# Decode attention of a hybrid decoder step: the order of page and rope-key loads, and the new tokens' attention moved ahead of the first scores

## The chip, the cores and the metric

The kernel runs on one core of one Trainium2 chip. The metric is device time in microseconds of one execution, median of several runs. Times inside the program are from one profiled execution, in us from the start of its span.

## What is computed

One inference step of a two-layer decoder trunk: an attention layer (MLA, latent attention with a paged cache), then a recurrent layer (RG-LRU). There are 1024 prompt tokens and 8 decode sequences of 8 new tokens each. The change lies in the attention of the decode sequences over their cached past (64 pages of 128 tokens per sequence) and over their own new tokens:

```python
def attend_sample(q_lat, q_pe, ckv_past, kpe_past, ckv_new, kpe_new):
    s_past = mla_scores(q_lat, q_pe, ckv_past, kpe_past)
    s_new = mla_scores(q_lat, q_pe, ckv_new, kpe_new)
    ...
    p = jax.nn.softmax(jnp.concatenate([s_past, s_new], axis=-1), axis=-1)
    ...
    return (jnp.einsum('bhtl,blc->bthc', p_past.astype(ckv_past.dtype), ckv_past)
            + jnp.einsum('bhtl,blc->bthc', p_new.astype(ckv_new.dtype), ckv_new))
```

A cached token has a latent of 256 values (`cache_ckv`) and a rotated rope key of 64 values (`cache_kpe`). Both are gathered through `page_table`.

## The kernel before

The program is a row of stages with a barrier between them: modulation, input projection, `latents`, `prompt_attention`, `decode_attention`, output projection, and the same for the second layer. In each stage every engine (SP and POOL issue DMAs, ACT, DVE, PE) has its own instruction list, which it works off in order; semaphores tie the lists together.

`latents` also turns the page table into row indices: `page_parts` for the rope keys, and `half_parts` (lines 569 to 571), two indices for each of these, since the latent pages are loaded in two halves.

`decode_attention` walks over 16 steps (`STEPS`): 4 pairs of sequences, each with 4 groups of 16 pages. A step x has these pieces.

- **Loads (POOL, indirect DMAs).** `load_ckv(x, half)` (line 1021) gathers half of the step's latent pages for both sequences, two DMAs of 1 MB; three buffers (`SLOTS`), so from step 3 on it waits for `v_quad`, that is for the values of step x-3 to have read that half. `load_rope_keys` (line 949) gathers the rope keys of both sequences, two DMAs of 0.5 MB, into two buffers; it waits until DVE has turned the rope keys of step x-2 (`kt_set`). The key loads of steps 0 and 1 are issued at the end of `prompt_attention`.
- **Turned keys (DVE).** `turn_keys(n)` (line 1106) transposes, for n = 5x + cp, one of five chunks of the step's keys for both sequences: cp = 0 is the rope keys, cp = 1 to 4 are the latents. A ring of 4 (`RING`) chunks; PE frees a chunk with `kt_used`.
- **Scores (PE).** `scores(x)` (line 1200): 160 matmuls over the five chunks.
- **Maximum and exponentials.** `maximum(x)` on DVE (lines 1115 to 1119) gives the running maximum, `exp(x)` on ACT (lines 1062, 1067) the probabilities `d_prob`.
- **Turn and values (PE).** `turn(x, q)` (line 1210) transposes a quarter of the probabilities, ACT copies it out (line 1075), `values(x, q)` (line 1223) multiplies it with the latent pages. `accumulate(x)` on DVE (lines 1127, 1129) adds the result to `o_acc`.

PE's order in a step is turn(x,0), turn(x,1), scores(x+1), turn(x,2), turn(x,3), values(x,0 to 3). DVE's order is:

```python
for x in range(STEPS):
    turn_keys(CPS * x + RING)
    if x + 1 < STEPS:
        turn_keys(CPS * (x + 1))
    maximum(x)
    ...
    (turn_keys of chunks 1 to 3 of step x + 1)
    if x:
        accumulate(x - 1)
```

The new tokens' part has its own small chain: scores (PE, lines 1175, 1179), mask, maximum and scale (DVE, lines 1143 to 1148), four exponentials (ACT, line 1050), transposes (PE, line 1237), a copy (ACT, line 1053), values (PE, line 1244) and a copy to `o_acc` (DVE, line 1156). Before, PE does its second half between scores(0) and turn(0,0), and `exp(0)` waits for it (`new_v`).

Besides, SP copies the queries of pairs 2 and 3 (`copy_queries`, lines 936 and 940) when pair 0 and pair 1 have been scored.

Of the kernel before, what the change touches and what calls it, by code (L numbers as in the profile page):

```python
# [21 lines left out]
F32, F32R, BF16, I32 = mybir.dt.float32, mybir.dt.float32r, mybir.dt.bfloat16, mybir.dt.int32  # L22
ds = bass.ds

P = 128
D = 1024
KC = D // P
NP, NB, NTOK = 1024, 8, 8
# [5 lines left out]
QL, KVL = 512, 256  # L34
# [5 lines left out]
GROUPS = PAGES // GP  # L40
# [458 lines left out]
def latents(nc, bank, io, k, u_T, a, outs):  # L499
# [3 lines left out]
    with ExitStack() as ctx:  # L503
        sb = lambda n, shape, dt=F32: ctx.enter_context(nc.sbuf_tensor(n, shape, dt))
        sem = k["semaphore"]
# [15 lines left out]
        with nc.Block() as block:  # L521
# [34 lines left out]
            @block.vector  # L556
            def _(dve):
                own = Chain(dve, own_d)


                dve.wait_ge(pages_in, 16)
                dve.tensor_copy(page_f[:], page_rows[:]).then_inc(pages_d, 1)
                dve.wait_ge(pages_p, 1)
                dve.tensor_copy(page_T[:], bank[0:GP, 7, 0:NB * GROUPS]).then_inc(pages_d, 1)
                dve.wait_ge(pages_p, 2)
                dve.tensor_scalar(a["parts"][:].rearrange("p (b g s) -> p b s g", s=2, g=GROUPS),
                                  bank[:, 7, 0:NB * GROUPS].rearrange("p (b s g) -> p b s g", s=2, g=GROUPS),
                                  float(PPP), k["part_of_page"][:], ALU.mult, ALU.add).then_inc(pages_d, 1)
                dve.wait_ge(pages_d, 3)
                for half in range(2):  # L570
                    dve.tensor_scalar(a["halves"][:, half, :], a["parts"][:], 2.0, float(half), ALU.mult, ALU.add).then_inc(pages_d, 1)
                def mean(g):
                    dve.wait_ge(sum_done, g + 1)
                    dve.tensor_scalar(rows4(rstd[:, g, :]), quarters(bank[:, 4 * g:4 * g + 4, :]), 1.0 / groups[g][3], EPS,
                                      ALU.mult, ALU.add).then_inc(ms_done, 1)

                def normalise(g):
                    c0, nch, gain, _ = groups[g]
                    dve.wait_ge(std_done, g + 1)
                    own.step(dve.reciprocal(rstd[:, g, :], rstd[:, g, :]))  # L580
                    for c in range(nch):
                        dve.scalar_tensor_tensor(u_T[:, c0 + c, :], u_T[:, c0 + c, :], k["feat"][:, gain + c:gain + c + 1],
                                                 rstd[:, g, :], ALU.mult, ALU.mult).then_inc(normed, 1)

                mean(0)
                normalise(0)
                mean(1)

                dve.wait_ge(table_in, 32)
                dve.wait_ge(sum_done, 3)  # L590
                own.done(dve.tensor_tensor(rows4(kpe_part[:]), quarters(bank[:, 0:4, :]), rows4(a["cos"][:]), ALU.mult))
                dve.wait_ge(sum_done, 4)
                own.done(dve.tensor_tensor(rows4(kpe[:]), quarters(bank[:, 4:8, :]), rows4(a["sin"][:]), ALU.mult))
                own.wait()
                dve.tensor_tensor(kpe[:], kpe[:], kpe_part[:], ALU.add).then_inc(kpe_done, 1)
                normalise(1)
                dve.wait_ge(kpe_hi, 1)
                own.done(dve.tensor_tensor(a["kpe_ll"][:], kpe[:, 0:NP], a["kpe_hh"][:].bitcast(F32), ALU.subtract))
# [345 lines left out]
def load_rope_keys(pool, io, u_T, a, x, loaded):  # L944

    pr, g = divmod(x, GROUPS)
    for s in range(2):
        at = 2 * GROUPS * pr + 2 * g + s
        pool.indirect_dma_start(u_T[:, 8 + 2 * (x % 2) + s, 0:NP], None, io["cache_kpe"][0].rearrange("n (q j) c -> (n q) (j c)", q=PPP),  # L949
                                bass.IndirectOffsetOnAxis(a["parts"][:, at:at + 1], 0)).then_inc(loaded, 16)  # L950


def decode_attention(nc, bank, io, k, u_T, a, outs):
# [6 lines left out]
    NPAIR, SLOTS, RING, CPS = NB // 2, 3, 4, 5  # L960
    STEPS = NPAIR * GROUPS
    PT_BANK, O_BANK = 4, 6
    HALF = H * NTOK
    J = PAGE // PPP
    with ExitStack() as ctx:
# [32 lines left out]
                                    "l_done", "o_done"))  # L998
        fin_d, o_turned, o_kept, v_done, v_out = (sem("d_" + n) for n in ("fin", "o_turned", "o_kept", "v_done", "v_out"))
        w_uv = lambda c: block_of(c)  # L1000

        with nc.Block() as block:
            @block.sync
# [10 lines left out]
            @block.gpsimd  # L1014
            def _(pool):
                def load_ckv(x, half):
                    pr, g = divmod(x, GROUPS)
                    for s in range(2):
                        at = 2 * GROUPS * pr + 2 * g + s
                        rows = slice(J // 2 * half, J // 2 * half + J // 2)  # L1020
                        pool.indirect_dma_start(ckv[:, x % SLOTS, s, rows, :].rearrange("p j c -> p (j c)"), None,  # L1021
                                                io["cache_ckv"][0].rearrange("n (q h j) c -> (n q h) (j c)", q=PPP, h=2),
                                                bass.IndirectOffsetOnAxis(a["halves"][:, half, at:at + 1], 0)
                                                ).then_inc(ckv_in[x % SLOTS][s], 16)

                def load_kpe(x):
                    for s in range(2):
                        pool.wait_ge(kt_set[s], CPS * (x - 2) + 1)
                    load_rope_keys(pool, io, u_T, a, x, kpe_in[x % 2])

                for x in range(SLOTS):
                    if x == 2:
                        load_kpe(x)
                    for half in range(2):
                        load_ckv(x, half)
                for x in range(SLOTS, STEPS):
                    load_kpe(x)
                    for half in range(2):
                        pool.wait_ge(v_quad, 4 * (x - SLOTS) + 2 * half + 2)
                        load_ckv(x, half)  # L1040

            @block.scalar
            def _(act):
# [50 lines left out]
            def _(dve):  # L1094
# [42 lines left out]
                        dve.wait_ge(o_done, x + 1)  # L1137
                        dve.tensor_scalar(o_norm[:], o_acc[:, pr, :], col(LINV, x), None, ALU.mult).then_inc(fin_d, 1)

                for n in range(RING):  # L1140
                    turn_keys(n)
                dve.wait_ge(new_s, 1)
                dve.tensor_tensor(s_new, bank[:, PT_BANK, 0:NPAIR * NTOK].rearrange("p (r t) -> p r t", t=NTOK),
                                  k["mask_new"][:].unsqueeze(1).broadcast_to([P, NPAIR, NTOK]), ALU.add).then_inc(new_add, 1)
# [1 line left out]
                dve.tensor_reduce(m_new, s_new, AX.X, ALU.max).then_inc(new_m, 1)  # L1146
                dve.wait_ge(new_m, 1)
                dve.tensor_scalar(nm_new[:], m_new, -SCALE, None, ALU.mult).then_inc(new_nm, 1)
                for x in range(STEPS):
                    turn_keys(CPS * x + RING)  # L1150
                    if x + 1 < STEPS:
                        turn_keys(CPS * (x + 1))
                    maximum(x)
                    if x == 0:
                        dve.wait_ge(new_v, 1)
                        dve.tensor_copy(o_acc, bank[:, O_BANK:O_BANK + 2, :].rearrange("p a (r c) -> p (a r) c", c=KVL)).then_inc(new_o, 1)
                        dve.wait_ge(new_o, 1)
                        dve.wait_ge(new_e, NPAIR)
                    if x + 1 < STEPS:
                        for s in range(2):  # L1160
                            for cp in range(1, RING):
                                turn_keys(CPS * (x + 1) + cp, (s,))
                    if x:
                        accumulate(x - 1)
# [6 lines left out]
            def _(pe):  # L1171
                pe.wait_ge(kpe_set, 2)
                for pr in range(NPAIR):
                    out = bank[:, PT_BANK, NTOK * pr:NTOK * pr + NTOK]
                    pe.matmul(out, a["qpe"][:, pr, :], kpe_new[:, pr, :], start=True, stop=False)
                    for c in range(VC):
                        for s in range(2):
                            half, b = slice(HALF * s, HALF * s + HALF), 2 * pr + s
                            mm = pe.matmul(out[half, :], a["qlat"][:, c, b, :], u_T[:, QC + c, NP + NTOK * b:NP + NTOK * b + NTOK],
                                           start=False, stop=(c == VC - 1), tile_position=(0, HALF * s))  # L1180
                mm.then_inc(new_s, 1)

                def scores(x):
                    pr, g = divmod(x, GROUPS)
# [47 lines left out]
                    mm.then_inc(o_turned, 1)  # L1232

                scores(0)
                pe.wait_ge(new_e, NPAIR)
                for pr in range(NPAIR):
                    mm = pe.transpose(bank[0:NTOK, PT_BANK + 1, P * pr:P * pr + P], p_new[:, pr, :], k["ident"][:])
                mm.then_inc(new_t, 1)
                pe.wait_ge(new_tk, 1)
                pe.wait_ge(new_in, 16)  # L1240
                for pr in range(NPAIR):
                    for s in range(2):
                        half = slice(HALF * s, HALF * s + HALF)
                        mm = pe.matmul(bank[half, O_BANK + pr // 2, KVL * (pr % 2):KVL * (pr % 2) + KVL],
                                       p_newT[:, P * pr + HALF * s:P * pr + HALF * s + HALF], ckv_new[:, 2 * pr + s, :],
                                       start=True, stop=True, tile_position=(0, HALF * s))
                mm.then_inc(new_v, 1)

                for x in range(STEPS):
                    turn(x, 0)  # L1250
                    turn(x, 1)
# [478 lines left out]
def build(nc, io, outs):  # L1730
    with ExitStack() as ctx:
# [25 lines left out]
        with ExitStack() as mla:  # L1757
# [11 lines left out]
            a["qr"] = own("q_rows", [P, 2, 10, P])  # L1769

            a["parts"] = own("page_parts", [P, NB * GROUPS], I32)
            a["halves"] = own("half_parts", [P, 2, NB * GROUPS], I32)
            with ExitStack() as prompt:
                own = lambda n, shape, dt=F32: prompt.enter_context(nc.sbuf_tensor(n, shape, dt))
                a["kpe_hh"], a["kpe_ll"] = own("kpe_hh", [P, NP], F32R), own("kpe_ll", [P, NP], F32R)
# [93 lines left out]
```

## Time and profile before

| | |
|---|---|
| median of 3 runs | 1664.73 us (1662.68 to 1668.54) |
| profiled execution | 1668.54 us, its span 1666.8 us |
| mean granted clock of PE over the span | 0.916 |
| busy over the span | PE 84%, DVE 44%, ACT 31%, POOL 11% |
| decode stage | about 743.5 to 1061.0 us |
| key loads (line 949) | 32 DMAs |
| page loads (line 1021) | 64 DMAs |

PE is the engine for matmuls, PEld its weight loads, DVE the vector engine, ACT the scalar engine, POOL GpSimd. In a timeline row the bracket is the idle time of the engine before the instruction and what ended it. The granted clock is in parts of 2.4 GHz: 1.00, or 0.50, which is 1.2 GHz.

### The profile page before, as it was taken

The numbers are of one execution on the slowest core, as the hardware profiler recorded it, in microseconds if no ns is written. First come the engines' busy times: TensorE is split into PE (matmuls) and PEld (weight loads), VectorE is DVE, ScalarE is ACT, GpSimd is POOL, SyncE is SP. The second block draws the span as 40 slices with busy tenths as digits, with TensorE's granted clock in tenths as the row PEclk, the third lists the DMA queues.
The fourth block names the chain that finished last, engine by engine and source line by source line (L and its number), as shares of the span: only waits on it lengthen the run. The fifth ranks groups of instructions, "written<-read, shape, count | busy, mean of one in ns | idle before, by whom it ended". The sixth has DMA issues, their size and how long they took to land. (4 is left out here: it accounts for less than half of the span.)

```text
span 1666.8 us, 25746 instructions
## 1 busy us (share of the span) xinstructions
PE 1408.1 (84%) x10571; PEld 1121.4 (67%) x10571; DVE 729.1 (44%) x1001; ACT 522.6 (31%) x741; POOL 181.9 (11%) x164
## 2 busy tenths in 40 slices
PE   4669999669999998977999999799599998920897
PEld 1259999548788787863555555478499998910585
DVE  1132010344436253537888887222176312369432
ACT  3412121223424242432222222243342322471332
POOL 0010000000000000012332330012200000044112
PEclk8759999869999999998999999899899998965899
DMA  9921110021001012027788774353211111000421
GB/s 325 380 60 51 38 50 13 27 65 32 1 26 31 25 31 76 15 78 319 293 320 303 288 310 163 97 166 116 79 39 51 38 38 50 0 0 0 168 101 63
DMA packets 102799, 180.38 MB, mean 108 GB/s; under 512 B 14757, under 2 KB 68907, under 8 KB 94538
## 3 DMA queue, kind: packets, MB, share of 16 engines
q1 hardware_dynamic: 88906, 95.50, 17.9%
q0 software_dynamic: 13824, 83.89, 13.0%
q8 instruction: 51, 0.84, 0.2%
q14 instruction: 18, 0.15, 0.0%
HBM read 162.10 MB, written 14.65 MB: 106 GB/s over the span
## 5 line engine op out<-in xcount | busy, mean ns | idle before, releaser
L80 PE MATMUL bank<-in_x_hi,in_w_hi 128*128 128x272 f32 x992 | 289.9, 292 | 19.9 <-DVE in_x_lo L413 19.8
L82 PE MATMUL bank<-in_x_hi,in_w_lo 128*128 128x272 f32 x992 | 289.0, 291 | 0.0
L81 PE MATMUL bank<-in_x_lo,in_w_hi 128*128 128x272 f32 x992 | 287.6, 290 | 0.0
L80 PEld LDWEIGHTS bank<-in_x_hi,in_w_hi 128*128 128x128 f32 x992 | 188.8, 190 | 20.3 <-issue 20.0
L81 PEld LDWEIGHTS bank<-in_x_lo,in_w_hi 128*128 128x128 f32 x992 | 189.2, 191 | 0.0
L82 PEld LDWEIGHTS bank<-in_x_hi,in_w_lo 128*128 128x128 f32 x992 | 188.7, 190 | 0.0
L1106 DVE STREAM_TRANSPOSE u_T<-ckv_pages 128x1024 f32<-128x1024 f32 x128 | 148.0, 1213 | 24.4 <-PE bank L1200 13.5
L1200 PE MATMUL bank<-u_T,q_rows 32*64 32x512 f32 x2560 | 146.9, 607 | 7.8 <-DVE u_T L1106 7.8
L403 DVE TENSOR_TENSOR in_w_lo<-in_w_raw,in_w_hi 128x1024 fp32r<-128x1024 f32 x31 | 38.0, 1225 | 239.9 <-ACT in_w_hi L355 239.8
L80 PE MATMUL bank<-out_w_hi,out_g_hi 128*128 128x512 f32 (+1 forms) x288 | 114.9, 399 | 15.0 <-DVE out_w_lo L1441 15.0
L1200 PEld LDWEIGHTS bank<-u_T,q_rows 32*64 32x64 f32 x2560 | 55.9, 136 | 87.5 <-issue 87.4
L1223 PE MATMUL bank<-ckv_pages,u_T 128*64 128x256 f32 x1024 | 114.0, 381 | 0.0
L81 PE MATMUL bank<-out_w_lo,out_g_hi 128*128 128x512 f32 (+1 forms) x288 | 113.5, 394 | 0.0
L82 PE MATMUL bank<-out_w_hi,out_g_lo 128*128 128x512 f32 (+1 forms) x288 | 113.4, 394 | 0.0
L355 ACT ACTIVATE in_w_hi<-in_w_raw 128x1024 fp32r<-128x1024 f32 x31 | 32.8, 1058 | 245.3 <-PE bank L82 203.4
L1223 PEld LDWEIGHTS bank<-ckv_pages,u_T 128*64 128x64 f32 x1024 | 72.1, 137 | 37.3 <-issue 2.6
L834 PE MATMUL bank<-u_T,w_q 128*128 128x272 f32 x384 | 91.8, 400 | 3.1 <-DVE q_lo L763 3.1
L1075 ACT ACTIVATE u_T<-bank 128x512 f32<-128x512 f32 x64 | 34.9, 595 | 189.3 <-PE bank L1210 189.3
L949 POOL DMA_INDIRECT u_T<-in_cache_kpe,page_parts x32 | 30.1, 942 | 553.6 <-DMA g_mid<-u_T 536.0
L1021 POOL DMA_INDIRECT ckv_pages<-in_cache_ckv,half_parts x64 | 59.9, 936 | 255.3 <-PE bank L1223 151.4
L834 PEld LDWEIGHTS bank<-u_T,w_q 128*128 128x128 f32 x384 | 73.8, 194 | 19.9 <-DVE q_lo L763 4.8
L905 PE MATMUL bank<-p_T,v_all 128*128 128x256 f32 (+1 forms) x320 | 70.0, 366 | 7.5 <-ACT p_T L746 7.5
(254 smaller groups left out, 2311.2 us busy)
## 6 DMA issues: line engine op xcount, KB each, us to landing
u_T<-in_w_ada SPq DMA_DIRECT2D x12, 2048.0 KB, 15.1
in_w_raw<-in_r_w_in SPq DMA_DIRECT2D x16, 512.0 KB, 3.8
in_w_raw<-in_a_w_in SPq DMA_DIRECT2D x15, 512.0 KB, 4.0
x_tiles<-in_x_prompt SPq DMA_DIRECT2D x8, 512.0 KB, 11.0
g_mid<-u_T SPq DMA_DIRECT2D x4, 1024.0 KB, 4.0
out_w_raw<-in_a_w_o SPq DMA_DIRECT2D x8, 512.0 KB
u_T<-g_mid SPq DMA_DIRECT2D x8, 512.0 KB, 5.7
out_x_in<-in_x_prompt SPq DMA_DIRECT2D x8, 512.0 KB, 4.5
```

Of the source, the lines that this page charges most:

```text
L80: pe.matmul(out, w_hi, x_hi, start=start, stop=False)
L81: pe.matmul(out, w_hi, x_lo, start=False, stop=False)
L82: return pe.matmul(out, w_lo, x_hi, start=False, stop=stop)
L355: act.activation(w_hi[:, b, :, :], w_raw[:, b, :, :], ACT.Copy).then_inc(w_hi_done, 1)
L403: dve.tensor_tensor(w_lo[:, b, :, :], w_raw[:, b, :, :], w_hi[:, b, :, :].bitcast(F32), ALU.subtract).then_inc(w_lo_done, 1)
L834: mm = pe.matmul(r[:, q, 0:cols], weights(c), x[:, c, cols * q:cols * q + cols], start=(c == 0), stop=(c == nch - 1))
L905: mm = pe.matmul(bank[:, 6 + bp % 2, q], v_all[:, j, v], p_T[:, j, q], start=(j == 0), stop=(j == top))
L1021: pool.indirect_dma_start(ckv[:, x % SLOTS, s, rows, :].rearrange("p j c -> p (j c)"), None, io["cache_ckv"][0].rearrange("n (q h j) c -> ...
L1075: act.activation(probT(q), bank[:, PT_BANK + q % 2, :], ACT.Copy).then_inc(pt_sb, 1)
L1106: dve.transpose(k_T(n, s).rearrange("p (j e) -> p j e", e=ROPE), src).then_inc(kt_set[s], 1)
L1200: mm = pe.matmul(bank[half, r, :], qr[rows, pr % 2, cb, half], keys, start=(cp == 0 and hb == 0), stop=(cp == CPS - 1 and hb == 1), tile_p ...
L1223: mm = pe.matmul(out[half, :], probT(q)[:, P * j + HALF * s:P * j + HALF * s + HALF], ckv[:, x % SLOTS, s, 4 * q + j, :], start=(q == 0 an ...
```

## The change

1. The two instructions that compute `half_parts` move from DVE's list in `latents` to the start of DVE's list in `decode_attention`, and POOL waits for them (`halves_set`) before its first page load.
2. POOL's order: before, the keys of step x are issued ahead of the pages of step x, from step 2 on. After, the pages of steps 0 to 2 come first, then keys 2, pages 3, keys 3, pages 4, and so on.
3. The whole of the new tokens' part is done ahead of `scores(0)` on PE, and on DVE directly behind the turned rope keys of step 0, ahead of all other turned keys.

```diff
@@ latents, DVE
-                dve.wait_ge(pages_d, 3)
-                for half in range(2):
-                    dve.tensor_scalar(a["halves"][:, half, :], a["parts"][:], 2.0, float(half), ALU.mult, ALU.add).then_inc(pages_d, 1)
@@ decode_attention
+        halves, halves_set = sb("half_parts", [P, 2, NB * GROUPS], I32), sem("halves_set")
@@ POOL
-                def load_kpe(x):
-                    for s in range(2):
-                        pool.wait_ge(kt_set[s], CPS * (x - 2) + 1)
-                    load_rope_keys(pool, io, u_T, a, x, kpe_in[x % 2])
-
+                pool.wait_ge(halves_set, 2)
                 for x in range(SLOTS):
-                    if x == 2:
-                        load_kpe(x)
                     for half in range(2):
                         load_ckv(x, half)
-                for x in range(SLOTS, STEPS):
-                    load_kpe(x)
-                    for half in range(2):
-                        pool.wait_ge(v_quad, 4 * (x - SLOTS) + 2 * half + 2)
-                        load_ckv(x, half)
+                for x in range(STEPS - 2):
+                    for s in range(2):
+                        pool.wait_ge(kt_set[s], CPS * x + 1)
+                    load_rope_keys(pool, io, u_T, a, x + 2, kpe_in[x % 2])
+                    if x + SLOTS < STEPS:
+                        for half in range(2):
+                            pool.wait_ge(v_quad, 4 * x + 2 * half + 2)
+                            load_ckv(x + SLOTS, half)
@@ DVE
-                for n in range(RING):
-                    turn_keys(n)
+                for half in range(2):
+                    dve.tensor_scalar(halves[:, half, :], a["parts"][:], 2.0, float(half), ALU.mult, ALU.add).then_inc(halves_set, 1)
+                turn_keys(0)
                 dve.wait_ge(new_s, 1)
...
                 dve.tensor_scalar(nm_new[:], m_new, -SCALE, None, ALU.mult).then_inc(new_nm, 1)
+                dve.wait_ge(new_v, 1)
+                dve.tensor_copy(o_acc, bank[:, O_BANK:O_BANK + 2, :].rearrange("p a (r c) -> p (a r) c", c=KVL)).then_inc(new_o, 1)
+                dve.wait_ge(new_o, 1)
+                dve.wait_ge(new_e, NPAIR)
+                for n in range(1, RING):
+                    turn_keys(n)
                 for x in range(STEPS):
...
                     maximum(x)
-                    if x == 0:
-                        dve.wait_ge(new_v, 1)
-                        dve.tensor_copy(o_acc, bank[:, O_BANK:O_BANK + 2, :].rearrange("p a (r c) -> p (a r) c", c=KVL)).then_inc(new_o, 1)
-                        dve.wait_ge(new_o, 1)
-                        dve.wait_ge(new_e, NPAIR)
@@ PE: the new tokens' transposes and values, unchanged, stand ahead of scores(0) instead of behind it
                 mm.then_inc(new_s, 1)
+                pe.wait_ge(new_e, NPAIR)
+                for pr in range(NPAIR):
+                    mm = pe.transpose(bank[0:NTOK, PT_BANK + 1, P * pr:P * pr + P], p_new[:, pr, :], k["ident"][:])
+                mm.then_inc(new_t, 1)
+                pe.wait_ge(new_tk, 1)
+                pe.wait_ge(new_in, 16)
...
+                mm.then_inc(new_v, 1)
```

## Rows read from the trace of the kernel before

**Rows 1.** The page, part 1: busy time of each engine over the span.

```profile
PE 1408.1 (84%) x10571; PEld 1121.4 (67%) x10571; DVE 729.1 (44%) x1001; ACT 522.6 (31%) x741; POOL 181.9 (11%) x164
```

**Rows 2.** Table of stretches: decode stage, one period; then clock, DMA share, GB/s.

```profile
743.50:1061.00 317.50, 304.15 (x3940) 166.00 (x3940) 236.87 (x253) 74.29 (x127) 86.15 (x92) 0.96 0.70 267
...
812.36:830.23 17.87, 17.87 (x242) 9.67 (x241) 14.53 (x16) 4.41 (x7) 5.61 (x6) 1.00 0.82 302
```

**Rows 3.** Timeline of one period: start, length, engine, line, idle before.

```profile
812.36 1.09 PE L1210 MATMUL bank<-c_ident,d_prob 128*128 128x128 f32 x8
...
813.38 8.84 PE L1200 MATMUL bank<-u_T,q_rows 32*64 32x512 f32 x160
...
817.76 2.33 DVE L1106 STREAM_TRANSPOSE u_T<-u_T 128x1024 f32<-128x1024 f32 x2
...
822.33 2.29 DVE L1115 TENSOR_REDUCE d_run<-bank 128x1 f32<-128x2048 f32 x1 [2.24 <-PE bank L1200]
...
824.92 6.88 DVE L1106 STREAM_TRANSPOSE u_T<-ckv_pages 128x1024 f32<-128x1024 f32 x6
...
827.09 0.19 ACT L1067 ACTIVATION_READ_ACCUMULATOR d_prob<-bank,d_run 128x1 f32 x1
```

**Rows 4.** Timeline of POOL's issues in the decode stage.

```profile
769.59 0.94 POOL L949 DMA_INDIRECT u_T<-in_cache_kpe,page_parts  x1 [8.37 <-DVE u_T L1106]
...
797.32 0.94 POOL L949 DMA_INDIRECT u_T<-in_cache_kpe,page_parts  x1 [0.30 <-issue]
...
809.26 0.94 POOL L1021 DMA_INDIRECT ckv_pages<-in_cache_ckv,half_parts  x1 [9.76 <-PE bank L1223]
...
812.71 0.94 POOL L1021 DMA_INDIRECT ckv_pages<-in_cache_ckv,half_parts  x1 [1.27 <-PE bank L1223]
...
816.43 0.93 POOL L949 DMA_INDIRECT u_T<-in_cache_kpe,page_parts  x1 [0.30 <-issue]
```

**Rows 5.** Line 949, issue to landing: all 32; pairs at 833.1 and 904.8.

```profile
DMA to landing us min/median/max: 9.1/10.0/16.4
...
DMA to landing us min/median/max: 11.4/12.0/12.6
...
DMA to landing us min/median/max: 11.2/11.7/12.2
```

**Rows 6.** PE after waits: timeline rows, and one row of the table of stretches.

```profile
39.31 1.09 PE L245 MATMUL bank<-c_ident,x_normed 128*128 128x128 f32 x8 [2.50 <-ACT x_normed L176]
...
773.97 1.97 PE L1210 MATMUL bank<-c_ident,d_prob 128*128 128x128 f32 x8 [2.16 <-ACT d_prob L1067]
...
774.00:779.40 5.40, 5.40 (x48) 2.74 (x56) 5.40 (x6) 1.20 (x2) 0.00 (x0) 0.50 1.01 419
...
1556.79 0.50 PE L80 MATMUL bank<-out_w_hi,out_g_hi 128*128 128x512 f32 x1 [2.63 <-DVE out_w_lo L1441]
...
1557.87 0.63 PE L81 MATMUL bank<-out_w_lo,out_g_hi 128*128 128x512 f32 x1
...
1560.86 0.54 PE L82 MATMUL bank<-out_w_hi,out_g_lo 128*128 128x512 f32 x1
```

**Rows 7.** Timeline of the decode stage's start.

```profile
744.13 0.93 POOL L1021 DMA_INDIRECT ckv_pages<-in_cache_ckv,half_parts  x1 [90.05 <-POOLq L1744]
...
755.53 1.25 DVE L1106 STREAM_TRANSPOSE u_T<-ckv_pages 128x1024 f32<-128x1024 f32 x1 [9.66 <-DMA ckv_pages<-in_cache_ckv,half_parts]
...
763.69 0.15 DVE L1143 TENSOR_TENSOR u_T<-bank,c_mask_new 128x32 f32<-128x32 f32 x1
...
764.30 0.30 ACT L1050 ACTIVATE u_T<-u_T,nm_new 128x8 f32<-128x8 f32 x1 [20.34 <-DVE nm_new L1148]
...
769.87 1.94 PE L1244 MATMUL bank<-d_prob,u_T 8*64 8x256 f32 x16 [0.68 <-ACT u_T L1053]
...
771.47 0.29 ACT L1062 ACTIVATE d_run<-d_stat,d_run 128x1 f32<-128x1 f32 x1 [1.65 <-DVE d_run L1119]
...
771.86 1.23 DVE L1156 COPY u_T<-bank 128x1024 f32<-128x1024 f32 x1 [0.43 <-PE bank L1244]
```

More of the change, by code:

```diff
@@ L1022, in load_ckv @@
                                                 io["cache_ckv"][0].rearrange("n (q h j) c -> (n q h) (j c)", q=PPP, h=2),
-                                                bass.IndirectOffsetOnAxis(a["halves"][:, half, at:at + 1], 0)
+                                                bass.IndirectOffsetOnAxis(halves[:, half, at:at + 1], 0)
                                                 ).then_inc(ckv_in[x % SLOTS][s], 16)
-                def load_kpe(x):
-                    for s in range(2):
-                        pool.wait_ge(kt_set[s], CPS * (x - 2) + 1)
-                    load_rope_keys(pool, io, u_T, a, x, kpe_in[x % 2])
+                pool.wait_ge(halves_set, 2)
                 for x in range(SLOTS):
-                    if x == 2:
-                        load_kpe(x)
                     for half in range(2):
                         load_ckv(x, half)
-                for x in range(SLOTS, STEPS):
-                    load_kpe(x)
-                    for half in range(2):
-                        pool.wait_ge(v_quad, 4 * (x - SLOTS) + 2 * half + 2)
-                        load_ckv(x, half)
+                for x in range(STEPS - 2):
[6 more added lines that the diff above has]
+                            load_ckv(x + SLOTS, half)
             @block.scalar
@@ L1181, in _ @@
                 mm.then_inc(new_s, 1)
+                pe.wait_ge(new_e, NPAIR)
[4 more added lines that the diff above has]
+                pe.wait_ge(new_in, 16)
+                for pr in range(NPAIR):
+                    for s in range(2):
+                        half = slice(HALF * s, HALF * s + HALF)
+                        mm = pe.matmul(bank[half, O_BANK + pr // 2, KVL * (pr % 2):KVL * (pr % 2) + KVL],
+                                       p_newT[:, P * pr + HALF * s:P * pr + HALF * s + HALF], ckv_new[:, 2 * pr + s, :],
+                                       start=True, stop=True, tile_position=(0, HALF * s))
+                mm.then_inc(new_v, 1)
                 def scores(x):
@@ L1234, in _ @@
                 scores(0)
[L1235 to L1247, printed above, removed]
                 for x in range(STEPS):
@@ L1771, in build @@
             a["parts"] = own("page_parts", [P, NB * GROUPS], I32)
-            a["halves"] = own("half_parts", [P, 2, NB * GROUPS], I32)
             with ExitStack() as prompt:
```

## The prediction

> **What bounds the kernel now.** I read the page first: PE is busy 84% of the span, DVE 44% [rows 1]. The change touches the decode attention and two small instructions ahead of it, so the next view is a table of stretches. The decode stage lasts from 743.5 to 1061.0 us, and PE is busy 304.15 of those 317.5 us [rows 2]. From its second step on it is a train of equal periods: in one of them, 812.36 to 830.23, PE is busy all 17.87 us, at granted clock 1.00 [rows 2]. PE sets the pace there. Whatever makes PE wait is paid in full, and whatever shortens another engine's work brings nothing.
>
> The timeline of that period shows how much room the others have [rows 3]. PE starts turn(2,0) at 812.36 and scores(3) at 813.38; after turn(2,2), turn(2,3) and values(2) comes turn(3,0), at 830.23. DVE turns the rope keys of step 4 at 817.76, in 2.33 us, and only behind them, in program order, comes `maximum(3)` at 822.33, which had waited 2.24 us for the scores. From the start of this maximum to the end of the exponentials (827.09 + 0.19 for reading the accumulator) it is 4.95 us, and turn(3,0) needs them. They are done 2.95 us before PE asks.
>
> POOL's queue is the third thing to read [rows 4]. In this period it issues the pages for step 4, the first half when half of values(1) is done (809.26), the second when all of it is done (from 812.71 on), and behind them a pair of rope-key loads (the second of the pair at 816.43). In the kernel before, that pair is for step 5 and is turned a whole period after the keys at 817.76. It has time: key loads land 9.1 to 16.4 us after issue, median 10.0 [rows 5]. Nobody waits for them.
>
> **Part one: the order in POOL's queue.** Before, the queue reads keys 3, pages 3, keys 4, pages 4 and so on. After, it reads pages 3, keys 3, pages 4, keys 4. The DMAs are the same in number and size, but each key pair from step 3 on moves behind a page load whose last half waits for values(x) to end. Keys 3 were issued at 769.59. They now go out where keys 4 stood, at 797.32 [rows 4], and DVE wants them one period ahead of 817.76, at 799.9 [rows 3]. In general keys x+3 are issued after values(x) and are wanted ahead of maximum(x+2), within the period that follows.
>
> How late: let V be the end of values(x), where the next turn starts. The third page load is issued 0.35 us behind it (812.71 against 812.36), the second key load 3.72 us behind that (816.43) [rows 3, 4]; with the median landing of 10.0 us [rows 5] the keys are there at V + 14.07. Then DVE turns them (2.33), the maximum and the exponentials follow (4.95), and PE's turn starts 0.05 later: 7.33 us. So turn(x+2,0) can't start before V(x) + 21.4. PE's own work for that stretch is 17.87, so the first such turn is late by 3.53 us.
>
> The next bound is V(x+1) + 21.4. V(x+1) was not delayed, since its period had begun on time. The bound then gives V(x) + 17.87 + 21.4, and PE, delayed once, arrives at V(x) + 21.4 + 17.87: the same. So the wait comes at every second step. Keys 3 to 15 are affected, which stand ahead of the turns of steps 2 to 14, and the waits fall at steps 2, 4, ... 14: seven.
>
> Two of the seven are dearer. The key pairs issued at 833.1 and 904.8, while SP copies the queries of later pairs, landed after 12.0 and 11.7 us in the middle [rows 5]. They stand behind values(2) and values(6) and so set steps 4 and 8: 5.5 and 5.2 us. Sum: 5 x 3.53 + 5.5 + 5.2 = 28.4 us.
>
> On this landing the trace and a rule differ. All 32 key loads took at least 9.1 us [rows 5]. The Trainium skill, page "DMA: Bandwidth & Descriptors", section "Anatomy of one DMA — SWDGE (gpsimd) path", fits one such DMA by about 2.0 us plus its bytes over 436 GB/s. By that fit a key load of 0.5 MB would land after an estimated 3.2 us, the turn could start at V + 14.6, and part one would cost nothing. The measured landing, behind four page loads of twice the size, is what the sum uses.
>
> **What the waits do to PE's clock.** PE has no wait of this size in the steady periods, so the nearest rows must do. After 2.16 us of waiting at 773.97 the granted clock was 0.50 (1.2 GHz) for the next 5.4 us [rows 6], where half the time is lost, 2.7 us. After 2.63 us at 1556.79, matmuls went from some 0.40 to 0.63 us, from 1557.87 to 1560.86 [rows 6]; eight of them start 0.43 us apart instead of 0.23, so 1.6 us are lost. After 2.50 us at 39.31 nothing was: eight transposes took 1.09 us, as in a steady period [rows 3, 6]. My waits are 3.5 to 5.5 us. The ends are 0 and 2.7 us each; I take 1.6, by the row after a wait nearest in length behind dense work. It delays the V from which the next key pair is issued, so it adds in full: 7 x 1.6 = 11.2 us, with 0 and 18.9 as ends.
>
> **Part two: the new tokens' attention ahead of scores(0).** Before, PE did its last piece at 769.87 to 771.81, while DVE ran maximum(0). The exponentials of step 0 then started at 771.86, and could have started at 771.47 + 0.29 = 771.76 [rows 7]: 0.1 us. DVE's mask, maximum and scale, some 0.4 us from 763.69 on, leave a stretch in which PE follows DVE. In the new place DVE is idle for 9.66 us, until the pages land at 755.53 [rows 7]. The block there starts at 748.25, when its scores are done, and takes 0.5 us on DVE, 4 x 0.3 for the exponentials, some 1.2 for transposes and copy, 1.94 for the last matmuls and 1.23 for the o_acc copy [rows 7], with handovers some 6.6 us. It ends by 754.9 and hides. If that cover were gone, the first page turn would move; 3 us is the bound. The o_acc copy leaves a stretch where scores(1) did not wait for DVE: nothing. Gain: 0.5 us.
>
> **Part three: the halved page indices.** Two small DVE instructions leave the latents stage, where nobody waited for them, and come first in the decode stage, where POOL now waits for them ahead of its first load (744.13) [rows 7]. At some 0.2 us each, like the mask at 763.69 (0.15), they delay it by 0 to 0.5 us, and the pages at 755.53 with it. I take 0.3. Keys 2 move behind pages 2, with more than a step to spare: nothing. Parts two and three together: -0.2 us, with -0.5 and +3 as ends.
>
> **Sum.** 28.4 + 11.2 - 0.2 = 39.4 us on the profiled execution of 1668.54 us (span 1666.8). That run lies 3.8 us above the median of the three, 1664.73, so the forecast is 1704 us.
>
> **The rivals.**
> *Clock kept* (22%): the waits come as worked out, but PE keeps its clock, as at 39.31. Against it: my waits are longer than that one. 1664.7 + 28.4 - 0.2 = 1693.
> *DVE falls behind too* (12%). A late maximum ends 4.95 + 0.05 - 2.29 = 2.7 us before PE's turn. Then come a gap of 0.3, the six page turns (6.88) [rows 3], the accumulation (0.6) and the ring's last pair (2.4): 7.5 us behind the turn. PE wants it at 1.02 + 4/5 of 8.84, that is 8.1. If this margin of 0.6 us is gone, or the bursts are slower, each wait grows by about 1 us: 1711. If the waits came at all 13 steps, it would be 1664.7 + 13 x 5.1 = 1731.
> *Not slower: the keys are hidden* (8%). This needs them to land within 10.0 - 3.53 = 6.5 us of issue. No key load did [rows 5], and the order of issue in the burst stays as it was. Then only -0.2 is left: 1664.5. The fit of the skill's page named above would have it so.
> *Faster* (3%): the hidden keys and, at the start, PE at full clock from 774.0 to 779.4 (2.7) with the 0.5. That makes 3.2 us and is still short of 0.3%.
>
> **Numbers.** My forecast has 55%, the others as given. 0.3% (5 us) is about what a measurement of this kernel can tell from no change. Faster 0.03, same 0.08, slower 0.89. The range 1689 to 1715 holds the forecast, the kept clock with somewhat shorter landings, and the first form of the DVE rival. It leaves out the hidden keys and waits at every step.
>
> **What would show it.** Right: DVE's key turns wait for the key loads 13 times, some 5 us each; PE's turn waits for the exponentials some seven times, 3 to 6 us, with granted clock 0.50 behind; periods alternate between 18 to 20 and 21 us; the other stages keep their lengths. Wrong: keys that land in under 7 us, waits in each period, or another wait in the stage's first 30 us.

## The result and the profile after

The changed kernel took 1706.69 us (median of 4 runs, 1703.76 to 1708.58), the kernel before 1663.70 (4 runs): a ratio of 1.0251, 95% interval 1.0224 to 1.0279, 43 us slower. The profiled execution took 1710.06 us, its span is 1708.3. Line numbers have moved: 1101 turns keys (1106 before), 1220 is the turn of the probabilities (1210), 946 a key load (949), 1019 a page load (1021), 1062 the exponentials (1067), 1110 the maximum (1115), 1188 the new tokens' values (1244), 1146 the o_acc copy (1156).

The page of the changed kernel, busy time over the span, answers to [rows 1]. PE's share fell only from 84% to 83%, because slow-clock work counts as busy, too:

```profile
PE 1423.5 (83%) x10571; PEld 1125.0 (66%) x10571; DVE 728.2 (43%) x1001; ACT 523.5 (31%) x741; POOL 181.9 (11%) x164
```

The view of waits of the changed kernel, decode stage: who waited for whom, total us, times, longest. DVE's group for the key loads is new; PE's for the exponentials was a single wait of 2.16 us before [rows 6]:

```profile
DVE u_T L1101 <- DMA u_T<-in_cache_kpe,page_parts: 78.9, 12, 11.1
...
PE bank L1220 <- ACT d_prob L1062: 37.0, 8, 5.9
```

DVE's 78.9 us are mostly slack that it has anyway. What costs is the second row. PE's timeline gives its eight waits one by one. The first stands ahead of turn(0,0); it is longer than before because the new tokens' block, which used to stand there, is gone [rows 6, 7]. The other seven are ahead of turns 2, 4, ... 14:

```profile
774.28 1.97 PE L1220 MATMUL bank<-c_ident,d_prob 128*128 128x128 f32 x8 [5.09 <-ACT d_prob L1062]
...
817.51 1.57 PE L1220 MATMUL bank<-c_ident,d_prob 128*128 128x128 f32 x8 [4.47 <-ACT d_prob L1062]
...
860.82 1.97 PE L1220 MATMUL bank<-c_ident,d_prob 128*128 128x128 f32 x8 [5.88 <-ACT d_prob L1062]
...
903.63 1.97 PE L1220 MATMUL bank<-c_ident,d_prob 128*128 128x128 f32 x8 [4.43 <-ACT d_prob L1062]
...
946.78 1.97 PE L1220 MATMUL bank<-c_ident,d_prob 128*128 128x128 f32 x8 [5.92 <-ACT d_prob L1062]
...
988.81 1.97 PE L1220 MATMUL bank<-c_ident,d_prob 128*128 128x128 f32 x8 [3.97 <-ACT d_prob L1062]
...
1029.73 1.97 PE L1220 MATMUL bank<-c_ident,d_prob 128*128 128x128 f32 x8 [3.61 <-ACT d_prob L1062]
...
1070.94 1.97 PE L1220 MATMUL bank<-c_ident,d_prob 128*128 128x128 f32 x8 [3.66 <-ACT d_prob L1062]
```

The seven sum to 31.9 us. The two at 860.82 and 946.78 are those of steps 4 and 8. The table of stretches shows four periods from one turn(x,0) to the next; it answers to [rows 2]. The columns are length, then busy time of PE, PEld, DVE, ACT and POOL, granted clock, DMA share, GB/s. A period with a wait at its end is long and holds 17.95 us of PE work. The one behind the wait has no idle time, but PE is busy for 19.48 or 20.43 us in it, at a mean granted clock of 0.91 and 0.88 (in the first 2.2 us behind the wait at 860.82 it was 0.50):

```profile
795.09:817.51 22.42, 17.95 (x243) 9.68 (x241) 11.65 (x14) 4.41 (x7) 8.91 (x10) 1.00 0.80 306
817.51:836.99 19.48, 19.48 (x240) 9.89 (x240) 16.49 (x17) 4.52 (x7) 2.35 (x3) 0.91 0.53 194
836.99:860.82 23.83, 17.95 (x243) 9.68 (x241) 12.47 (x15) 4.41 (x7) 9.36 (x10) 0.96 0.95 344
860.82:881.25 20.43, 20.43 (x242) 10.62 (x242) 18.16 (x20) 4.80 (x8) 1.87 (x2) 0.88 0.38 142
```

The first of these waits, followed through the timeline of the changed kernel (values(0) ends about 795.1; compare [rows 3, 4]). Keys 3 go out at 797.94 and 799.18, behind the four page loads. DVE waits 9.68 us for them and turns them at 810.25, the maximum starts at 812.54, the exponentials end at 817.45, and PE's turn starts at 817.51:

```profile
797.94 0.93 POOL L946 DMA_INDIRECT u_T<-in_cache_kpe,page_parts  x1 [0.30 <-issue]
...
799.18 0.94 POOL L946 DMA_INDIRECT u_T<-in_cache_kpe,page_parts  x1 [0.30 <-issue]
...
810.25 2.37 DVE L1101 STREAM_TRANSPOSE u_T<-u_T 128x1024 f32<-128x1024 f32 x2 [9.68 <-DMA u_T<-in_cache_kpe,page_parts]
...
812.54 2.25 DVE L1110 TENSOR_REDUCE d_run<-bank 128x1 f32<-128x2048 f32 x1
...
817.26 0.19 ACT L1062 ACTIVATION_READ_ACCUMULATOR d_prob<-bank,d_run 128x1 f32 x1
```

The whole difference of the two spans, 41.5 us, adds up from the timelines. From turn(1,0) to turn(15,0) it is 295.12 us (795.09 to 1090.21) against 250.87 (794.49 to 1045.36): 44.25 more, of which 31.9 are the seven waits and 12.3 slow clock behind them. The start of the stage, up to turn(1,0), is 1.04 us longer, its end is the same, the stages ahead are 0.44 shorter and those behind it 3.35. The last is in stages that were not changed. Over the profiles of the ten kernels of this study they took 600.4 to 604.4 us, from PE's first instruction behind the decode stage to the end, and the profile of the kernel before is the longest of the ten (604.4; the changed kernel's is 601.0), so the 3.35 us are scatter.

The 1.04 us are of that kind, too. The start of the stage, up to turn(1,0), took 51.0 and 50.0 us in the two kernels with the old start, and 49.8 to 52.0 us in the seven with the new one (without the one that fills PE's first wait, below).

The start of the stage in the changed kernel answers to [rows 7]:

```profile
743.69 0.94 POOL L1019 DMA_INDIRECT ckv_pages<-in_cache_ckv,half_parts  x1 [90.11 <-DVE half_parts L1136]
...
751.57 3.25 PE L1188 MATMUL bank<-d_prob,u_T 8*64 8x256 f32 x14 [0.68 <-ACT u_T L1048]
...
755.29 1.22 DVE L1146 COPY u_T<-bank 128x1024 f32<-128x1024 f32 x1 [6.75 <-PE bank L1188]
```

POOL's first load is issued 0.63 us after DVE's first instruction (743.06), as before (743.50 to 744.13): the indices cost nothing. The new tokens' block ended at 756.5 instead of the 754.9 that I had forecast, because PE ran it at its slow pace (granted clock 0.50). DVE turned the first page at 756.55, 13.5 us after its first instruction, against 12.0 before, and then waited for the second pages anyway.

### The profile page after: what moved, and what is told of

It is laid out like the page before. It is cut to its first block and busy times, and to the rows that moved or that the text cites. A ratio compares the mean times of both kernels' runs of the same rounds, so it can differ in the third digit from the quotient of the medians.

```text
span 1708.3 us, 25746 instructions
## 1 busy us (share of the span) xinstructions
PE 1423.5 (83%) x10571; PEld 1125.0 (66%) x10571; DVE 728.2 (43%) x1001; ACT 523.5 (31%) x741; POOL 181.9 (11%) x164
## 5 line engine op out<-in xcount | busy, mean ns | idle before, releaser
L1210 PE MATMUL bank<-u_T,q_rows 32*64 32x512 f32 x2560 | 153.9, 628 | 1.8 <-DVE u_T L1101 1.8
L80 PE MATMUL bank<-out_w_hi,out_g_hi 128*128 128x512 f32 (+1 forms) x288 | 115.3, 401 | 11.8 <-DVE out_w_lo L1437 11.8
```

What stands on the lines that cost most here:

```text
L80: pe.matmul(out, w_hi, x_hi, start=start, stop=False)
L1210: mm = pe.matmul(bank[half, r, :], qr[rows, pr % 2, cb, half], keys, start=(cp == 0 and hb == 0), stop=(cp == CPS - 1 and hb == 1), tile_p ...
```

## The experiments

**Which part of the change costs.** The kernel before with the new order of POOL's queue alone:

```diff
                 for x in range(SLOTS):
-                    if x == 2:
-                        load_kpe(x)
                     for half in range(2):
                         load_ckv(x, half)
-                for x in range(SLOTS, STEPS):
-                    load_kpe(x)
-                    for half in range(2):
-                        pool.wait_ge(v_quad, 4 * (x - SLOTS) + 2 * half + 2)
-                        load_ckv(x, half)
+                for x in range(STEPS - 2):
+                    for s in range(2):
+                        pool.wait_ge(kt_set[s], CPS * x + 1)
+                    load_rope_keys(pool, io, u_T, a, x + 2, kpe_in[x % 2])
+                    if x + SLOTS < STEPS:
+                        for half in range(2):
+                            pool.wait_ge(v_quad, 4 * x + 2 * half + 2)
+                            load_ckv(x + SLOTS, half)
```

> The kernel before with the new order of POOL's queue and nothing else. Theory (late keys, all of the loss is theirs): the seven waits of PE ahead of turns 2, 4, ... 14 stand as in the changed kernel, about 32 us in all (4.0 each, 5.9 at steps 4 and 8), with some 11 us of slow clock behind them: 1704 to 1709, the changed kernel's time within 3 us. Rival (the moved new-token block or the indices on POOL's path carry part of it): at least 3 us less than the changed kernel, 1703 or below.

Measured: 1708.15 us (4 runs), ratio 1.0257 (1.0241 to 1.0273). That is the changed kernel's loss. The waits of its decode stage:

```profile
DVE u_T L1102 <- DMA u_T<-in_cache_kpe,page_parts: 75.8, 12, 11.0
...
PE bank L1206 <- ACT d_prob L1063: 34.2, 8, 6.3
```

One of PE's eight waits, 2.16 us, is that of step 0, as before; the other seven sum to 32.0. From turn(1,0) to turn(15,0) this kernel took 298.92 us, so the slow clock cost 16 us there, 1.4 to 3.0 per wait and 4 more than in the changed kernel; its start up to turn(1,0) was 2 us shorter than the changed kernel's.

The other two parts, that is the changed kernel with POOL's old order (`load_kpe` as in the lines taken out above):

> The changed kernel with POOL's old order: parts two and three alone. Theory: no wait of PE from step 1 on, periods of 17.87 us, and a start that is some 1 us longer than before, as in the changed kernel: 1662 to 1667, no difference that can be told. Rival: the changed start triggers something later (a burst that collides, a clock that falls): more than 5 us above the kernel before.

Measured: 1665.36 us (11 runs), ratio 1.0009 (0.9998 to 1.0019). The only wait of PE for the exponentials is that of step 0, 5.09 us. From the stage's first instruction to values(0) it is 44.18 us against 43.93 before. Moving the new tokens' part and the indices makes no difference that these runs can tell.

**Where in the queue the keys may stand.** The changed kernel with the keys ahead of the second half of the pages, still behind the wait for values(x):

```diff
+                for x in range(SLOTS, STEPS):
+                    pool.wait_ge(v_quad, 4 * (x - SLOTS) + 2)
+                    load_ckv(x, 0)
+                    pool.wait_ge(v_quad, 4 * (x - SLOTS) + 4)
+                    load_kpe(x)
+                    load_ckv(x, 1)
```

> The changed kernel, but the key pair goes out ahead of the second half of the pages instead of behind it; it still stands behind the wait for the end of values(x). It has 2 MB of pages ahead of it in the queue instead of 4, and is issued 2.5 us earlier. Theory (position in the burst): keys at V + 1.6 + 0.94 + about 7 = V + 9.5, PE's turn possible at V + 16.8, which is under 17.87: no waits, 1662 to 1668. Rival A (what hurts is that keys stand behind the wait for values(x) at all): the waits stay at 3 to 4 us, 1695 or more. Rival B (a key load takes 9.5 us whatever is ahead of it, so only the 2.5 us of earlier issue count): keys at V + 12.0, waits of 1.5 us at every second step and little loss of clock: 1674 to 1684.

Measured: 1665.13 us (10 runs), ratio 1.0005 (0.9996 to 1.0015). The loss is gone, both rivals fall. From its timeline, one period, from turn(2,0) at 808.16 to turn(3,0) at 826.04:

```profile
809.76 0.94 POOL L946 DMA_INDIRECT u_T<-in_cache_kpe,page_parts  x1 [0.31 <-issue]
...
817.57 2.37 DVE L1105 STREAM_TRANSPOSE u_T<-u_T 128x1024 f32<-128x1024 f32 x2 [3.93 <-DMA u_T<-in_cache_kpe,page_parts]
...
824.58 0.19 ACT L1066 ACTIVATION_READ_ACCUMULATOR d_prob<-bank,d_run 128x1 f32 x1
826.04 1.09 PE L1224 MATMUL bank<-c_ident,d_prob 128*128 128x128 f32 x8
```

From the start of the second key load's issue to DVE's turn it is 7.81 us, against 11.07 in the changed kernel (799.18 to 810.25). From turn(1,0) to turn(15,0) it is 250.94 us, as before (250.87). DVE still waits 3.93 us for the keys, but the exponentials end 1.27 us before PE asks. A wait of DVE costs nothing as long as DVE turns the keys within some 10.6 us of the end of values(x): 17.87 less the 7.26 from its turn to PE's; here it was 9.41. The room is thin. For step 10 the second key load landed after 9.1 us, DVE turned the keys at 944.39, and turn(10,0) at 951.64 waited for the exponentials, 0.06 us late.

Between the two places, with one page load of the second half ahead of the keys and one behind:

```diff
+                    pool.wait_ge(v_quad, 4 * (x - SLOTS) + 4)
+                    load_ckv(x, 1, (0,))
+                    load_kpe(x)
+                    load_ckv(x, 1, (1,))
```

> The changed kernel, with the key pair inside the second half of the pages: one page load of 1 MB, the two key loads, the other page load. The second key load is issued at V + 2.83 and has 3 MB of pages ahead of it. Theory (lateness of the keys passes into a wait at every second step, one for one): landing about 8.3 us after the issue ends, between the 6.9 of two loads ahead and the 9.7 of four, so keys at V + 12.1, PE's turn possible at V + 19.4, seven waits of about 1.5 us, 3 us at steps 4 and 8: 14 us, and 0 to 11 us of slow clock behind them, 1678 to 1689. Rival (DVE's slack takes up part of it, only lateness above some 2 us is paid): 1670 or less. Rival (waits at each of 13 steps): 13 waits of PE in the profile and 1690 or more.

Measured: 1675.19 us (4 runs), ratio 1.0069 (1.0053 to 1.0084), 11 us. PE waits ahead of the same seven turns, 0.84, 2.82, 1.51, 2.44, 2.35, 1.08 and 1.13 us, 12.2 in all. Two of them in its timeline:

```profile
848.38 1.09 PE L1225 MATMUL bank<-c_ident,d_prob 128*128 128x128 f32 x8 [2.82 <-ACT d_prob L1067]
...
887.62 1.09 PE L1225 MATMUL bank<-c_ident,d_prob 128*128 128x128 f32 x8 [1.51 <-ACT d_prob L1067]
```

The turns behind took 1.09 us, the full-clock length, after each of the seven. From turn(1,0) to turn(15,0) it is 265.24 us, 14.4 more than before: 12.2 of waits, and 2 of slow clock, nearly all in the period behind the longest wait (848.38 to 868.17, 19.79 us, against 18.09 for this step before). The mean wait was 1.7 us where 2.0 were expected (12.2 us in all instead of 14), and the median time lies 3 us under the range given. Waits at all 13 steps, and slack that swallows the lateness, are both excluded.

**What the slow clock costs.** The changed kernel with matmuls into an unused part of a PSUM bank, in the place of PE's waits:

```diff
                 def turn(x, q):
                     if q == 0:
+                        if x and x % 2 == 0:
+                            for _ in range(24):
+                                pe.matmul(bank[:, O_BANK, KVL:KVL + P], k["ident"][:], k["ident"][:], start=True, stop=True)
                         pe.wait_ge(e_done, x + 1)
```

> The changed kernel, with 24 matmuls of 128 columns into an unused part of a PSUM bank on PE ahead of each late turn (steps 2, 4, ... 14): they fill about 3.1 us of each wait and change no result. Theory (each wait costs its length and 1.6 us of slow clock behind it): the waits keep their end, the filler hides in them, granted clock stays 1.00 behind them, and 7 x 1.6 = 11 us come back: 1694 to 1698. Rival (the clock's fall costs nothing of its own, as the turn behind is bound by the keys two steps on): unchanged, 1704 to 1709.

Measured: 1705.68 us (4 runs). Taken alone it looks like the rival, but the filler was mis-sized. Its row shows 48 matmuls in 5.62 us: a 128-column matmul of float32 has two records. Turn(2,0) at 815.52 in that run followed the filler with no wait, as it did at five of the seven steps. So there the filler was longer than the wait, and cost itself most of what it had saved. With 15:

> The changed kernel with a shorter filler: 15 matmuls of 128 columns ahead of each late turn, which take about 3.5 us (24 took 5.62), less than the mean wait of 4.0. Theory: the filler hides in the waits, PE shows waits of 0 to 2.4 us behind it, granted clock stays 1.00 behind them and seven times 1.6 us come back: 1694 to 1698. Rival (the slow clock behind the waits costs nothing of its own): 1704 or more.

Measured: 1697.02 us (4 runs, 1692.52 to 1698.75), ratio 1.0197 (1.018 to 1.0214), 9.7 us less than the changed kernel. Its timeline at steps 2 and 4, and the table for the period behind the first filler, from turn(2,0) to turn(3,0):

```profile
811.15 3.62 PE L1217 MATMUL bank<-c_ident 128*128 128x128 f32 x30
814.61 1.04 PE L1223 MATMUL bank<-c_ident,d_prob 128*128 128x128 f32 x8
815.57 8.84 PE L1210 MATMUL bank<-u_T,q_rows 32*64 32x512 f32 x160
...
850.41 3.62 PE L1217 MATMUL bank<-c_ident 128*128 128x128 f32 x30
856.44 1.09 PE L1223 MATMUL bank<-c_ident,d_prob 128*128 128x128 f32 x8 [2.42 <-ACT d_prob L1062]
```

```profile
814.61:832.53 17.92, 17.88 (x242) 9.61 (x240) 14.28 (x16) 4.41 (x7) 3.13 (x4) 1.00 0.63 234
```

The period took 17.92 us instead of 19.48, scores(3) in it 8.84 us instead of 9.98, and the granted clock stayed 1.00. The remaining waits sum to 5.4 us (one of them, 0.59 us, at step 7), and from turn(1,0) to turn(15,0) it is 281.51 us instead of 295.12, 13.6 less. With filler and waits the decode steps are 30.6 us longer than in the kernel before; the changed kernel's waits alone are 31.9, and the slow clock comes on top. So the clock makes some 12 us of the 13.6. The slow clock behind the waits is a cost of its own, which dummy work can take away while the delay stays.

**The two dearer waits.** The changed kernel without SP's copies of the queries of pairs 2 and 3, and without PE's wait for them (those pairs are scored with the queries of pairs 0 and 1):

> The changed kernel without SP's copies of the queries of pairs 2 and 3 (these pairs are then scored with the queries of pairs 0 and 1, so a part of the computation is left out). Theory (the copies slow the bursts behind values(2) and values(6), and make the waits at steps 4 and 8 dearer): all seven waits of PE are 3.5 to 4.5 us, the two that were 5.9 among them, and the sum falls from 32 to about 28 us. Rival (the two are dearer for another reason): they stay at 5.9.

Measured, one run: 1699.64 us. The waits of steps 2 and 3, then 4, 6 and 8:

```profile
812.22 1.09 PE L1215 MATMUL bank<-c_ident,d_prob 128*128 128x128 f32 x8 [3.03 <-ACT d_prob L1059]
...
830.98 1.09 PE L1215 MATMUL bank<-c_ident,d_prob 128*128 128x128 f32 x8 [0.82 <-ACT d_prob L1059]
...
851.16 1.47 PE L1215 MATMUL bank<-c_ident,d_prob 128*128 128x128 f32 x8 [2.23 <-ACT d_prob L1059]
...
893.39 1.97 PE L1215 MATMUL bank<-c_ident,d_prob 128*128 128x128 f32 x8 [4.58 <-ACT d_prob L1059]
...
935.17 1.09 PE L1215 MATMUL bank<-c_ident,d_prob 128*128 128x128 f32 x8 [3.03 <-ACT d_prob L1059]
```

The waits of steps 4 and 8 fell from 5.9 to 2.23 and 3.03, and all sum to 25.8 us. The copies do make them dearer: DVE turned the keys of these two steps 9.7 and 9.6 us after the second issue, against 12.5 us for both in the changed kernel. Not all waits lie in the range I gave (3.5 to 4.5), and a small one shows at step 3. My reading, which no run tests: PE kept its clock behind the 3.03 us at step 2, so turn(3,0) came on the very bound that the keys set for it, and a landing a little later than the one before it shows as a wait there and shortens the next. The rows also show that the length of a wait alone does not tell what the clock does: the turn behind 3.03 us took 1.09 us, the one behind 2.23 us 1.47, and the period behind that one was 19.71 us long, 1.6 more than before.

**A start at full clock.** In the kernels with the new tokens' part in front, PE waits 5.1 us ahead of turn(0,0), and turn and scores(1) behind it are slow (1.97 and 10.91 us in the changed kernel). The kernel with POOL's old order, and 20 of the same matmuls ahead of turn(0,0):

```diff
                     if q == 0:
+                        if x == 0:
+                            for _ in range(20):
+                                pe.matmul(bank[:, O_BANK, KVL:KVL + P], k["ident"][:], k["ident"][:], start=True, stop=True)
```

> The changed kernel with POOL's old order, and 20 matmuls of 128 columns into an unused part of a PSUM bank ahead of turn(0,0), where PE waits 5.09 us for the exponentials of step 0. Expected: turn(0,0), turn(0,1) and scores(1) at full clock, 1.09 and 8.84 us instead of 1.97 and 10.9; about 2.5 us less than the same kernel without them (1665.4), about 1663, which 5 rounds may or may not tell from the kernel before. Rival (the clock is slow there whatever PE does in the 5 us ahead): 1665.

Measured: 1662.13 us (11 runs, 1659.16 to 1666.9), ratio to the kernel before 0.9990 (0.9980 to 0.9999); it is 3.2 us less than the kernel with POOL's old order alone, where 2.5 were expected. Turn(0,0) and scores(1) ran at full clock:

```profile
769.87 1.09 PE L1227 MATMUL bank<-c_ident,d_prob 128*128 128x128 f32 x8 [0.46 <-ACT d_prob L1066]
770.89 8.84 PE L1214 MATMUL bank<-u_T,q_rows 32*64 32x512 f32 x160
```

It is the fastest kernel of this study by its median, but its 2 us are just at the edge of what these runs can tell.

## Why the prediction was right

The forecast was 1704 us, the measured time 1706.7, and the mechanism is the one described: late keys, PE's wait at every second step, and slow clock behind it. That the two times are so close is in part luck. The forecast had 39.6 us more for the decode steps, where the profile shows 44.25, and the stages behind happened to be 3.35 us shorter. Step by step:

- *PE sets the pace of the decode stage, so each wait is paid.* Right: 44.25 us more in the decode steps, 43 us more in the median.
- *The keys go out behind the pages and come after they are wanted.* Right, and by the order alone: 1708.15 with it, 1665.36 without it. DVE's waits for keys number 12 in the profile, not 13, and are not some 5 us each: they alternate between 8.8 to 11.1 and 0.8 to 2.9 us.
- *The wait comes at every second step, seven times.* Right, with seven waits also where the keys stand in the middle of the half (without the copies there was an eighth, of 0.82 us, at step 3). The periods behind a wait took 19.3 to 20.4 us, the others 21.6 to 23.9 (22.42, 19.48, 23.83, 20.43 above); I had written 18 to 20 and 21, and left the two dear waits out of the 21.
- *5 x 3.53 + 5.5 + 5.2 = 28.4 us of waits.* Mis-sized: they were 31.9, and the term is the landing. DVE waits for both loads of a pair, so the later one counts, and that is the second. I took the median over all key loads, 10.0 [rows 5]. (I also read that line as 32 landings; by its parts the view has 28 of them, as it gives none for the four loads issued ahead of the stage.) In the trace before, the ten second loads outside the two dear pairs landed after 9.7 to 11.8 us, 10.35 in the mean, with the first of each pair at 9.1 to 9.7. In the changed kernel DVE turned the keys of the five plain waits (the seven without steps 4 and 8) 11.07, 11.04, 10.56, 10.22 and 10.27 us after the second issue, 10.63 in the mean. That is 0.63 more than my term, and the mean wait of the five was 4.03 instead of 3.53. The other terms held: 799.18 - 795.09 = 4.09 us for the second issue behind PE's turn (4.07), and 7.26 from DVE's turn to PE's (7.33).
- *The copies make steps 4 and 8 dearer by 2.0 and 1.7.* Right: 5.88 and 5.92 against 4.03, and the late landing went with the copies (12.5 us with them, 9.7 and 9.6 without).
- *1.6 us of slow clock behind each wait.* Right in size: 12.3 us in seven, 1.76 each; with the filler of 15 the median fell by 9.7 us and the decode steps by 13.6. The single losses range from 1.4 to 2.3 us, and to 3.0 with the new order alone, so that one row for all seven came out so near is luck, too.
- *Part two gains 0.5 us, part three costs 0.3.* Missed in part two: I had costed the new tokens' block in its new place with durations that PE had shown at full clock. It ran at the slow one there, 3.25 us instead of 1.94 for the last matmuls, ended 1.6 us later than forecast and held up the first page turn. The indices cost nothing. In the runs the two parts together are 0.09% (-0.02 to 0.19) and can't be told from nothing. The second pages came 16.0 us after the stage's start in the changed kernel against 14.5 before. Over the kernels with the new block in front they came after 15.0 to 16.0 us, or had landed by 14.8 where PE's first wait was filled; the other one without the block had 14.6. Why is open.

Of the rivals, the kept clock was at work with the keys inside the half, behind six of the seven waits (0.84 to 2.44 us); behind the seventh, 2.82 us, the turn was at full clock and the period 1.7 us longer than before. Which waits bring the clock down is open. DVE falling behind was not seen: the periods behind a wait have no idle time of PE. By the fit on the Trainium skill's page "DMA: Bandwidth & Descriptors", section "Anatomy of one DMA — SWDGE (gpsimd) path", the keys would have been there an estimated 3.2 us after issue. Here the second load of a pair took 7.6 us in the median of 13 pairs with two page loads of its burst ahead of it, 8.9 with three and 10.5 with four (read from the landings that the view gives, otherwise from the start of DVE's turn). So in these bursts the bytes ahead weigh more than the transfer's own.

## What to carry to other kernels

Where one engine issues its DMAs in the order of its list, look twice at a small load that is wanted soon and stands behind a large one that waits for a buffer. Compute its arrival from the event that releases the large one, add what is queued ahead of it and the chain from its arrival to the bottleneck engine, and compare with the period. It may stand behind the wait, as with the keys ahead of the second half, but the room there was thin. Here a wait of PE did not delay the release of the next load, so the lateness was paid at every second step. Each wait of 3.6 us or more also brought a slow-clock loss of its own, 1.4 to 3.0 us, so small shifts of the load (one place in the queue, 1675 instead of 1707) were worth more than their length.

## What the runs showed of the hardware

- Of two equal loads issued 1.24 us apart, the second landed after the longer time, by 0.4 to 2.1 us in the twelve steady pairs of the kernel before; a median over both hides the one that decides. (In the changed kernel one pair of those that can be read, issued at 987.61, had 9.3 and 9.2 us.)
- The second key load of 0.5 MB landed 6.6 to 9.1 us after its issue (median 7.6) with two page loads of 1 MB of its burst ahead of it, 7.6 to 10.6 (median 8.9) with three, and 9.2 to 12.5 (median 10.5) with four.
- In dense work, PE's turns took 1.09 us behind waits of 0.8 to 2.8 us (keys inside the half) and behind 3.03 us (without the copies), but 1.47 behind one of 2.23 us in that same run. They took 1.59 behind 3.12 us (the new order alone) and 1.23 to 1.97, mostly 1.97, behind 3.6 us and more. In the changed kernel, the mean granted clock in the period behind a wait was 0.88 to 0.92.
- 24 float32 matmuls of 128 columns took 5.62 us and 15 took 3.62, in 48 and 30 records.
